# Modulation blocks 10 and 11 loaded ahead of branch c, and the second output projection by column half, in a two-block kernel

**Profile.** How to read it: one execution, slowest core, us unless ns; L and a number is a source line. 1 busy time by engine, 2 the same in 40 slices (tenths; PEclk the granted TensorE clock), 3 DMA queues, 4 the chain that set the end, 5 groups by cost and what they waited for, 6 DMA issues and landing times.

```text
span 1995.0 us, 22025 instructions
## 1 busy us (share of the span) xinstructions
PE 1661.1 (83%) x8692; PEld 1023.0 (51%) x8692; DVE 978.4 (49%) x1886; ACT 551.3 (28%) x959; POOL 609.7 (31%) x396
## 2 busy tenths in 40 slices
PE   7899986787777777778999999999999976767765
PEld 6785852232322222326999988987895411112211
DVE  6462766886788775544573895554434100000001
ACT  4342421212213212114443546445621000000001
POOL 3441633444444444434573205443320000000000
PEclk9999989999999999999999999999999978677877
DMA  8755599999999999994544433554588999999997
GB/s 340 310 182 217 205 365 411 421 421 421 422 421 421 422 421 417 419 419 156 169 150 160 146 127 127 185 175 150 182 349 331 420 421 421 422 421 421 421 422 297
DMA packets 92373, 634.88 MB, mean 318 GB/s; under 512 B 10956, under 2 KB 13772, under 8 KB 16616
## 3 DMA queue, kind: packets, MB, share of 16 engines
q1 hardware_dynamic: 50832, 353.39, 45.4%
q0 software_dynamic: 36864, 268.45, 32.6%
q10 hardware_dynamic: 4568, 11.56, 1.7%
HBM read 632.28 MB, written 1.08 MB: 317 GB/s over the span
## 4 chain that ended last, share of the span: by engine, by line
PE 44%; DMA 40%; DVE 11%; ACT 3%; issue 2%; POOL 1%; ACTq 0%; SPq 0%; DVEq 0%; POOLq 0%
DMA t<-in_expert_uv,t 19%; DMA t<-in_eg 6%; DMA t<-in_ed 5%; PE ps L594 5%; PE ps L589 5%; PE ps L591 5%; DMA ring<-in_ed 4%; PE ps L819 4%; PE ps L653 3%; DVE t L2121 3%; PE ps L822 3%; PE ps L666 3%; DMA ring<-in_eg 3%; PE ps L609 2%; PE ps L610 2%; PE ps L615 2%
## 5 line engine op out<-in xcount | busy, mean ns | idle before, releaser
L181 POOL TENSOR_TENSOR t<-ring,t 128x1024 fp32r<-128x1024 f32 x125 | 317.3, 2549 | 476.2 <-ACT t L173 475.8
L819 PE MATMUL ps<-t 128*128 128x512 f32 x488 | 269.7, 635 | 155.6 <-ACT t L1473 155.5
L2796 POOL DMA_INDIRECT t<-in_expert_uv,t x244 | 273.6, 1121 | 356.6 <-PE ps L822 335.8
L2121 DVE CUSTOM_DVE_ANT_0 t<-t 128x1024 f32<-128x1024 f32 x244 | 299.8, 1234 | 162.9 <-DMA t<-in_expert_uv,t 160.3
L173 ACT ACTIVATE t<-ring 128x1024 fp32r<-128x1024 f32 x220 | 230.3, 1054 | 222.3 <-PE ps L594 72.7
L822 PE MATMUL ps<-t 128*128 128x512 f32 x488 | 255.9, 607 | 0.0
L819 PEld LDWEIGHTS ps<-t 128*128 128x128 f32 x488 | 86.1, 195 | 315.1 <-ACT t L1473 251.0
L181 DVE TENSOR_TENSOR t<-ring,t 128x1024 fp32r<-128x1024 f32 x95 | 138.9, 1470 | 140.0 <-ACT t L173 137.3
L1129 PE MATMUL ps<-t 128*32 128x512 f32 x856 | 141.9, 760 | 65.8 <-DMA t<-in_ed 24.3
L589 PE MATMUL ps<-t 128*128 128x256 f32 x1120 | 162.6, 288 | 12.0 <-ACT t L173 6.2
L1466 ACT ACTIVATE t<-t 128x2 f32<-128x2 f32 x129 | 26.2, 203 | 505.9 <-DVE t L2121 505.5
(11 more groups left out here) (385 smaller groups left out, 1905.0 us busy)
## 6 DMA issues: line engine op xcount, KB each, us to landing
ring<-in_w_in SPq DMA_DIRECT2D x82, 1024.0 KB, 5.0
t<-in_eg SPq DMA_DIRECT2D x43, 1024.0 KB, 26.8
t<-in_ed SPq DMA_DIRECT2D x36, 1024.0 KB, 27.2
t<-in_eu SPq DMA_DIRECT2D x28, 1024.0 KB, 27.2
ring<-in_eu SPq DMA_DIRECT2D x27, 1024.0 KB, 26.6
ring<-in_ed SPq DMA_DIRECT2D x21, 1024.0 KB, 27.4
ring<-in_ada_w SPq DMA_DIRECT2D x20, 1024.0 KB, 7.7
ring<-in_eg SPq DMA_DIRECT2D x17, 1024.0 KB, 27.0
```

What stands on the lines that cost most here:

```text
L181: e.tensor_tensor(p.lo, p.view, p.hi.bitcast(F32), ALU.subtract).then_inc(self.w.lo[eng], 1)
L819: ins = e.matmul(sums[tt][0], s.diag[col % 4], v[:, 1024:1536], start=first, stop=last)
L2121: ins = e.tensor_tensor_reduce(out=g[:, 0:1024], in0=g[:, 0:1024], in1=s.hN[:, col // 128, :], scale=1.0, scalar=0.0, op0=ALU.mult, op1=AL ...
L2796: m.gathered[s.place[col]].up(e.indirect_dma_start(out=s.gb[col], out_offset=None, in_=m.a_in["expert_uv"], in_offset=bass.IndirectOffsetO ...
```

**Old kernel.**

| what | value |
| --- | --- |
| time, median of 3 | 1995.91 us (1994.18 to 1996.86) |
| span of the profiled execution | 1995.0 us |
| PE busy | 1661.1 us (83%) |
| DVE busy | 978.4 us (49%) |
| ACT busy | 551.3 us (28%) |
| chain that ended last | PE 44%, DMA 40%, DVE 11%, ACT 3% |
| DMA, 1540 to 1640 us | 406 to 429 GB/s in slices of 5 us |
| DMA, 1500 to 1530 us | 360, 416, 288, 349, 223, 96 GB/s in slices of 5 us |

**Task.**

```python
mod = (silu(c) @ ada_w + ada_b)[:, None, :]
sh1, sc1, gt1, sh2, sc2, gt2 = split(mod, 6, axis=-1)      # 12 blocks of 512 columns
h = rmsnorm_2(x, norm1_g) * (1.0 + sc1) + sh1
(aq, ak, av, iq, ik, iw, bq, bf, bi, bg, cq, ck, cv, cg, ga, gb, gc) = split_cols(h @ w_in)
...
merged = (sigmoid(ga) * (o_a @ w_branch_a)
          + sigmoid(gb) * (o_b @ w_branch_b)
          + sigmoid(gc) * (o_c @ w_branch_c))
x = x + gt1 * (merged @ w_out)
h2 = rmsnorm_2(x, norm2_g) * (1.0 + sc2) + sh2
x = x + gt2 * hier_moe(h2, rg_w, rg_b, re_w, re_b, e_gate, e_up, e_down)
```

**Patch.** Modulation blocks 10 and 11 move from the head of the expert ring to the mixers' ring, right behind blocks 8 and 9 and ahead of branch c; TensorE multiplies them there, and ScalarE copies them out after the branch products. Each pair of branch c results shares one bank, and VectorE merges a pair in two instructions of 512 columns instead of four of 256. The output projection makes column half 0 of both tiles, then half 1 of both; the transposes of the normed tile 0 come behind it.

```diff
-    m.mod.update({n: [m.w.raw(src) for src in halves(a["ada_w_2"][n])] for n in (8, 9)})
+    m.mod.update({n: [m.w.raw(src) for src in halves(a["ada_w_2"][n])] for n in range(8, 12)})
     for n in range(4):
         s.sp.expect(pair(wc, n), "GV", "wide")
...
-    m.mod.update({n: [o.w.raw(src) for src in halves(a["ada_w_2"][n])] for n in (10, 11)})
...
-                ins = e.matmul(outs[j], w[:, k, cs], y[:, k, :], start=first and i == 0 and k == 0,
-                               stop=last and i == 2 and k == 3)
+                ins = e.matmul(outs[j], w[:, k, cs], y[:, k, :], start=first and i == k == 0 and not (shared and j),
+                               stop=last and i == 2 and k == 3, skip_group_check=shared)
...
+def pe_raw_both(m, e, key, xT, chunks):
+
+    for n in range(2):
+        ps = [m.b.claim(e, (key, tt, n)) for tt in range(2)]
+        for i, tt in ((0, 0), (0, 1), (1, 0), (1, 1)) if n == 0 else ((0, 0), (1, 0), (0, 1), (1, 1)):
+            c = chunks[n][i]
+            if tt == 0:
+                e.wait_ge(*m.w.ready(c))
+            for j in range(4):
+                k = 4 * i + j
+                ins = e.matmul(ps[tt], xT[:, k, tt * 128:tt * 128 + 128], r3(c.ap, 4)[:, j, :], start=k == 0, stop=k == 7)
+            if tt:
+                m.w.through[c.n] = m.b.told(ins, (key, tt, n))
+            elif i:
+                m.b.told(ins, (key, tt, n))
...
-    for n in (8, 9):
+    for n in range(8, 12):
         pe_mod(m, e, m.w, n)
...
-    wo = [s.wo[0:2], s.wo[2:4]]
-    run(pe_raw_out(m, e, "wo3", s.mT, wo, 0))
-    for step, _ in enumerate(pe_raw_out(m, e, "wo3", s.mT, wo, 1)):
-        if step == 2:
-            pe_turn_tile(m, e, "hT4", r3(m.hold, 2)[:, 0, :], 0, m.h3)
+    pe_raw_both(m, e, "wo3", s.mT, s.wo)
+    pe_turn_tile(m, e, "hT4", r3(m.hold, 2)[:, 0, :], 0, m.h3)
...
-            for n in (10, 11):
-                pe_mod(m, e, o.w, n)
...
     e.wait_ge(*b.full(("mc4", 3, 3)))
+    for n in (10, 11):
+        if n == 11:
+            e.wait_ge(*b.full(("modsum", 8)))
+        e.wait_ge(*b.full(("mod", n)))
+        b.emptied(e.activation(o.late4[n - 10], b.ap(("mod", n)), ACT.Copy), ("mod", n))
...
-                b.emptied(e.tensor_tensor(s.tmp[:, j, :], g, b.ap(key)[:, 0:256], ALU.mult), key)
+                b.emptied(e.tensor_tensor(s.tmp, g, r3(b.ap(key), 2), ALU.mult), key)
                 e.wait_ge(*b.taken(key))
-                ins = e.tensor_tensor(d, d, s.tmp[:, j, :], ALU.add)
+                ins = e.tensor_tensor(d, d, s.tmp, ALU.add)
...
+    for tt in range(2):
+        m.v(added(tt, 0))
+    for tt in range(2):
+        m.residual.up(added(tt, 1))
+        if tt:
+            dve_out(m, e, ("hT4", 0, 0), m.s4.hT[:, 0:4, 0:128], 4)
         e.wait_ge(m.residual.sem, m.residual.n)
         dve_norm(m, e, m.x, m.grow[1], hN, (tt,))
```

More of the change, by code:

```diff
@@ L413, in lay_out @@
     t_("GV", 15, 16, 17, 18), n_("GV", 19, 23, 20, 24, 21, 25, 22, 26), t_("GV", 31, 32)
-    m.mod.update({n: [m.w.raw(src) for src in halves(a["ada_w_2"][n])] for n in (8, 9)})
+    m.mod.update({n: [m.w.raw(src) for src in halves(a["ada_w_2"][n])] for n in range(8, 12)})
     for n in range(4):
         s.sp.expect(pair(wc, n), "GV", "wide")
-    s.wo = [m.w.raw(v) for n in range(2) for v in halves(a["w_out_2"][n])]
+    s.wo = [[m.w.raw(v) for v in halves(a["w_out_2"][n])] for n in range(2)]
     at, inner, as_f32 = Box(), ExitStack(), ExitStack()
@@ L506, in lay_out @@
     cqk, oct_, rest = ([ar(scope, HALF) for _ in range(n)] for n in (2, 2, 4))
-    o.hgT = [r3(ar(scope, 512), 4) for _ in range(2)]
+    hgT = [ar(scope, 512) for _ in range(2)]
+    o.hgT, o.late4 = [r3(t, 4) for t in hgT], [o.hge[0], hgT[0]]
     o.both, o.gates, o.pos = ar(scope, 64), ar(scope, 64), ar(scope, 64)
@@ L520, in lay_out @@
             for name, q in order}
+    o.count = len(o.w.chunks)
     o.dense = {}
@@ L641, in pe_rows_tile, with pe_block_pair @@
         m.b.told(ins, sub(key, 0))
-def pe_block_pair(m, e, rest, p, outs, xs, first, last):
+def pe_block_pair(m, e, rest, p, outs, xs, first, last, shared=False):
     xh, xl = xs
@@ L1071, in pe_retention @@
             if kq == 0:
-                ps += [b.claim(e, ("mc", 2 * q + j)) for j in range(2)]
-            ins = pe_block_pair(m, e, s.sp.rest, p, [x[:, 0:256] for x in ps[2 * q:2 * q + 2]],
-                                [x[:, 4 * i:4 * i + 4, :] for x in s.hT], kq == 0, kq == 3)
+                ps.append(b.claim(e, ("mc", q)))
+            ins = pe_block_pair(m, e, s.sp.rest, p, [ps[q][:, 0:256], ps[q][:, 256:512]],
+                                [x[:, 4 * i:4 * i + 4, :] for x in s.hT], kq == 0, kq == 3, True)
             s.sp.through[p.n] = b.told(ins, ("mc4", kq, q))
             if kq == 3:
-                for j in range(2):
-                    b.done["mc", 2 * q + j] = b.done["mc4", kq, q]
+                b.done["mc", q] = b.done["mc4", kq, q]
+    order = [("mod", 8), ("mod", 9), *(("mc", q) for q in range(4)), ("mod", 10), ("mod", 11)]
+    b.usable, b.next = [b.at[key][0] for key in order], 0
     for n in (8, 9):
@@ L1194, in pe_experts @@
     for n in (10, 11):
-        pe_mod_sum(m, e, n, o.hge[n - 10])
+        pe_mod_sum(m, e, n, o.late4[n - 10])
     up("eu", 0)
@@ L1731, in act_retention @@
         e.wait_ge(*m.residual.turn("act"))
-        act_norm(m, e, m.x, r.tab[:, 512:1536], (tt,))
+        act_norm(m, e, m.x, m.s4.sel_f[:, 0:1024], (tt,))
         if tt == 0:
@@ L1741, in act_routing @@
     act_out(m, e, ("hT4", 1, 1), o.hT[:, 4:8, 128:256], n=4)
-    for n in (10, 11):
-        e.wait_ge(*b.full(("mod", n)))
-        b.emptied(e.activation(o.hge[n - 10], b.ap(("mod", n)), ACT.Copy), ("mod", n))
 def act_experts(m, e):
@@ L2518, in dve_retention @@
             s.sp.take(e, "V")
-            for j in range(2 if kq == 3 else 0):
-                key, d, g = ("mc", 2 * q + j), s.mT[:, 2 * q + j, :], s.sg[:, 2 * q + j, :]
+            if kq == 3:
+                key, d, g = ("mc", q), s.mT[:, 2 * q:2 * q + 2, :], s.sg[:, 2 * q:2 * q + 2, :]
                 e.wait_ge(*b.full(key))
                 e.wait_ge(*b.taken(("gate2", "c", q // 2, q % 2)))
-                b.emptied(e.tensor_tensor(s.tmp[:, j, :], g, b.ap(key)[:, 0:256], ALU.mult), key)
+                b.emptied(e.tensor_tensor(s.tmp, g, r3(b.ap(key), 2), ALU.mult), key)
                 e.wait_ge(*b.taken(key))
-                ins = e.tensor_tensor(d, d, s.tmp[:, j, :], ALU.add)
+                ins = e.tensor_tensor(d, d, s.tmp, ALU.add)
+                if q < 3:
+                    m.v(ins)
         if kq < 2:
@@ L2540, in dve_retention, with added @@
     hN = r3(m.hold, 2)
-    for tt in range(2):
[L2542 to L2552, removed]
+    def added(tt, n):
+        key, xs = ("wo3", tt, n), m.x[:, tt, n * 512:n * 512 + 512]
+        e.wait_ge(*b.full(key))
+        b.emptied(e.tensor_tensor(s.rel, b.ap(key), m.grow[0][:, n * 512:n * 512 + 512], ALU.mult), key)
+        e.wait_ge(*b.taken(key))
+        return e.tensor_tensor(xs, xs, s.rel, ALU.add)
+    for tt in range(2):
+        m.v(added(tt, 0))
[3 more added lines that the diff above has]
+            dve_out(m, e, ("hT4", 0, 0), m.s4.hT[:, 0:4, 0:128], 4)
         e.wait_ge(m.residual.sem, m.residual.n)
@@ L2889, in sync_program @@
     load(e, we, at + 2, at + 3)
-    load(e, we, at + 3, 194)
+    load(e, we, at + 3, m.s4.count)
     e.wait_ge(m.counted.sem, 1)
     with e.If(e.value_load(m.s4.many[0:1, 0:1], min_val=0, max_val=256) > SLOTS):
-        load(e, we, 194, len(we.chunks))
+        load(e, we, m.s4.count, len(we.chunks))
     e.wait_ge(m.fin_row.sem, 2)
```

**Forecast.** Bound: a serial chain of weights, splits and products up to the first expert product, then the expert weight stream at about 421 GB/s. Sum: 13 + 3.5 - 0.3 = 16 us, so 2012 us; range 2003 to 2017.

**Effect.** Run time went up by 0.62%.

| what | before | after |
| --- | --- | --- |
| time, median | 1995.86 us | 2008.88 us |
| ratio, 95% interval | | 1.0062 (1.005 to 1.0074) |
| span of the profiled execution | 1995.0 us | 2006.9 us |
| DVE busy | 978.4 us | 975.3 us |
| PE busy | 1661.1 us | 1671.4 us |

The account below looks back on a forecast made before the run.

Parts of the forecast that it names:

- the wait ahead of branch c: Start of the branch c products: branch c's chunks wait for ring slots behind four modulation chunks, 13 us on the path.
- branch c's second chunk: Before the branch products: ScalarE waits for this chunk, which lands near 1452 instead of 1439.
- the merge on wider tiles: VectorE's merge of paired branch c results in wider instructions: saves 0.3 us.
- the serial chain: Up to the first expert product at 1543 us: weights, splits and products one after another set the time.
- the projection: Output projection to last normed write: both tiles normed one after the other, ending at 1530.4 instead of 1526.95, adds 3.5 us.
- tile 0 is complete only at 1516.0: Output projection by column half: the time when tile 0's products are done and its norm can start.
- the stream: Expert weight queue: four chunks already loaded (10 us) are lost again in a pause until the first expert product; net about 0.

**Why the prediction was right, and where its parts were not.**

**The main cause.** All mixer weights pass through a ring of six chunks that one queue fills in order, and the change put the four chunks of modulation blocks 10 and 11 ahead of branch c's. So branch c could not start: its products began 14.5 us later, counted from a product that the change does not touch, and TensorE was idle 9.9 us before them. With the two blocks put back into the expert ring, and all else of the change kept, the kernel took 1995.2 us, the time of before (ratio 1.0004). With the blocks kept in the mixers' ring but loaded behind branch c, it took 1998.8 us instead of 2008.9.

**Right: the wait ahead of branch c.** The prediction put it at 13 us by counting which slot each chunk needs, and when its last reader is done. The first chunk of branch c was issued at 1440.15 and landed at 1448.4 (forecast: issue 1441.3, landing 1449.4; this execution ran 1.2 us ahead of the one before). A kernel that multiplied blocks 8 and 9 earlier, so that their slots were free in time, splits the 14.5 us. It got 5.2 us back: that was the late slots. The other 9.3 stayed, in two parts. The chunk that ScalarE waited for landed 5.5 us later than before, because three modulation chunks still transferred ahead of it: branch c's first chunk took 11.2 us from issue to landing in that kernel, where a lone chunk takes 4.9. And from that landing to the first product it was 8.5 us, 3.9 more than before. The Trainium skill (DMA: Bandwidth & Descriptors, "Anatomy of one DMA — SWDGE (gpsimd) path") says that DMA engines do not wait on semaphores; the issuing sequencer does, ahead of the dispatch. The trace agrees: block 11's first chunk was issued only at 1438.44, when a product had freed its slot, and branch c's chunks, behind it in the queue, followed from 1440.15 on; ScalarE waited 20.15 us.

**Wrong link inside it.** The prediction let ScalarE wait for branch c's second chunk and then need the 4.65 us of before. In fact it waited for the first chunk, which landed 10.6 us later than the second had before (by the same count), not 13. But then ScalarE had three splits, a table load of 1.28 us and the gate copies to do one after the other, of which two splits, a table load and one copy had been done ahead of the wait before: 8.5 us from the first landing to the first product. The errors of -2.4 and +3.9 us nearly cancel, and leave the term 1.5 us short.

**Missed: the clock.** After 9.9 us of idleness the granted TensorE clock was 0.50, its lower level of 1.2 GHz, for the first 5.09 us of branch products: 24 products there, against 42 at a granted clock of 1.00 before. Branch products and merge took 50.4 us instead of 48.1, 2.3 us that the sum did not hold (2.5 in the products alone; 0.2 came off behind them, as it did with the blocks put back, and that is what the merge on wider tiles saved, 0.3 forecast). The prediction called the serial chain the bound, but priced the products after the gap by rows at full clock. The Trainium skill (TensorE: Matmul & The Clock Gate, "What's actually happening") says that the throttled state is the default and activity releases it; this trace agrees. Where the blocks stood behind branch c there was no such gap, and the granted clock over the branch products was 1.00.

**Wrong: the projection, +3.5 us forecast, -0.2 measured.** The step that failed was "tile 0 is complete only at 1516.0", 24.3 us after the start. In the second column half the new loop makes all products of tile 0 before those of tile 1, so tile 0 is complete after 48 of 64 products, not 56: 21 us after the start. Its norm then runs beside the last 16 products, which belong to tile 1. From the start of the projection to the last normed write it was 35.1 us, 35.2 before. With the projection put back to the old order, the kernel took 2010.0 us, as slow as with the new one.

**Not in the sum: the routing, +0.8 us.** Before, the products of blocks 10 and 11 ran between the routing of the two tiles. Without them TensorE had more idle stretches there, and the 16 routing products over tile 1 ran at a granted clock of 0.50 and took 3.60 us; before they took 1.95 at 1.00. They took 3.60 us in all four kernels that had the blocks in the mixers' ring, and 1.95 with the blocks put back. The lower clock made the routing products some 1.8 us longer; 0.7 us more passed ahead of them, and 1.7 less behind them, where it was the kernel before that ran partly at the lower clock.

**Mis-sized: the stream, 0 forecast, -4.3 us measured to the end, about half of it the stream.** The mechanism was as forecast: the freed slots hold four more expert chunks, and then the queue stands still until an expert product frees a slot (1553.4 to 1562.0). But before, the queue had idled in that stretch too. It moved 351 GB/s there, not 421, so the pause costs 2.8 MB of the 4.2 MB and not all. 1.4 MB remain, by estimate 3.3 us. From the first expert product to the end it was 452.1 us before and 447.8 after. But with the blocks put back, in the order of before, it was 450.1: some 2 us of the 4.3 belong to how that one execution of before ran. Four residual products in its tail ran at the lower clock level (3.78 us against 1.98 after, and 1.98 with the blocks put back). That leaves 2.3 us for the stream where the bytes give 3.3; the difference is not explained.

**The sum.** Forecast 13 + 3.5 - 0.3 + 0 = 16; measured 14.5 + 2.3 - 0.2 + 0.8 - 4.3 = 13.1. The large term was right in its mechanism and 1.5 us short, and that put the time into the range. That the forecast missed by only 3 us is luck in part: the projection and the stream made it 8 us too high, the short wait, the clock, the merge and the routing 5 us too low.

**What to carry to other kernels.**

Before moving a load forward in a ring that one in-order queue fills, list what follows it: for each chunk, the slot it needs and the instruction that frees it. A load that is needed late, put ahead of one that is needed now, delays it by its own transfer and by its slot's release. Placed behind the urgent ones, the same load cost 3 us here and not 13. It was still not faster than leaving it alone: its products had been hidden between the routings, and behind branch c their 3.6 us were on the path. And where a step opens a gap of 7 to 10 us in front of TensorE, add some 2 us for products at the lower clock behind it.

**What the runs showed of the hardware.**

The idle gap of 9.9 us cost 2.5 us in the 384 branch products behind it, through the clock (48.8 us in the chain of waits against 46.3 where there was no gap). But the length of the gap does not set the price: the kernel with the projection in the old order had a gap of 9.9 us too and paid 1.6 (47.9 us), as much as the kernel with blocks 8 and 9 made earlier, whose gap was 7.0 us. In both of these, 29 products ran in the first 5.09 us, not 24 (granted clock 0.64, not 0.50). What decides between the two was not tested.

Products taken out of a stretch where they were hidden can slow those that stay: the 16 routing products took 1.95 us where the modulation products ran shortly before them, and 3.60 where they did not.

Switching ScalarE's table in the waiting chain took 1.28 us and nothing more that shows: the split before it ended at 1449.45, the load ran from 1449.47, and the next activation started at 1450.76.
